# Modulation tiles in the mixing projections, and seven block products for the 512-token FFN

## What was changed

The 512-token FFN is made a fourth fast FFN: 20 of its 22 pairs become seven block products with halves of 256 tokens, 1680 matmuls of 256 columns in the place of 960 of 512, with five runs and output units in six parts of four instead of three parts of eight. In its runs GpSimd instead of VectorE makes the low parts of the three weight blocks of a pair that are no sums. Of the modulation tiles, 56 go to the projections of the two mixes (32 and 24, one or two behind each unit's copy on VectorE); the fast FFNs of 768 tokens keep 24 each (two at the start, two ahead of the first run, one a pair), and the 512-token FFN has none. The mix waits for its tiles before it goes on to the rotary and Fourier steps.

```diff
-MOD_PLAN = [(2, 4, 1, (5, 5, 6, 6)), (2, 2, 1, (4, 4, 4, 4)), (2, 2, 1, (4, 4, 4, 4))]
-MOD_FINISH = [[(0, 16, 64)], [(0, 64, 72), (1, 0, 32)], [(1, 32, 72)]]
+MOD_PLAN = [(2, 2, 1, (0, 0, 0, 0))] * 3 + [(0, 0, 0, (0, 0, 0, 0))]
+MOD_RANGE = [(16, 40), (40, 72), (72, 96), (96, 120), (120, 144), (144, 144)]
+MOD_FINISH = [[(0, 16, 40)], [(0, 40, 72)], [(1, 0, 24)], [(1, 24, 48)], [(1, 48, 72)], []]
...
+    JUNK2 = place("mod_products2", [P, D], BF16, a_t + 6144)
...
-    fast = [idx for idx, sub in enumerate(subs) if sub["kind"] == "ffn" and sub["T"] == T1]
+    fast = [idx for idx, sub in enumerate(subs) if sub["kind"] == "ffn"]
     for idx, sub in enumerate(subs):
         sub["fo"] = fast.index(idx) if idx in fast else None
+        sub["mods"], sub["finish"] = MOD_RANGE[idx], MOD_FINISH[idx]
...
+    def mix_mods(sub, j):
+
+        return 2 if sub["T"] == T1 or j < 8 else 1
+
+    def half_tokens(fo):
+
+        return subs[fast[fo]]["T"] // 2
+
+    def quarter(i, j, x, ht):
+
+        return H[:, x, 4 * i:4 * i + 4, ht * j:ht * j + ht]
...
+            def mix_loads(u, sub):
+
+                tiles = iter(range(*sub["mods"]))
+                w_load(u)
+                sp.wait_ge(erow_ready, sub["in"]["eh"] + 2)
+                for j in range(16):
+                    for _, t in zip(range(mix_mods(sub, j)), tiles):
+                        mod_load(t)
+                    w_load(u + j + 1)
+                w_loads(u + 17, 7)
...
-                elif idx == 1:
-                    w_loads(u, 24)
+                elif sub["kind"] == "mix":
+                    mix_loads(u, sub)
...
+            def run_lows(g):
+
+                for n, (m, p) in enumerate(ORDER):
+                    if m in PURE:
+                        pool.wait_ge(block_hi, PRODUCTS * g + n + 1)
+                        pool.tensor_tensor(w_block(n, 1), raw_half(g, p, *PURE[m]), w_block(n, 0).bitcast(F32),
+                                           ALU.subtract).then_inc(block_low_pure, 1)
...
                 for g in range(RUNS):
+                    if sub["T"] == SEQ:
+                        run_lows(RUNS * sub["fo"] + g)
                     low_parts(u, 4)
...
+                act.wait_ge(mod_used, sub["mods"][1])
                 for r in range(4):
...
-                if q + 3 < PRODUCTS:
+                if q + 3 < PRODUCTS and (half_tokens(g // RUNS) == T1 // 2 or ORDER[q + 3][0] in SUM_BANK):
                     n = q + 3
                     m, p = ORDER[n]
                     dve.wait_ge(block_hi, PRODUCTS * g + n + 1)
...
+                tiles = iter(range(*sub["mods"]))
                 for j in range(10):
                     dve.wait_ge(unit_done, u + j + 1)
...
                     ins.then_inc(psum_read, 1)
+                    mod_tiles(tiles, mix_mods(sub, j), JUNK2)
...
                     if j > 10:
                         value_rows(j - 1)
+                    if j < 16:
+                        mod_tiles(tiles, mix_mods(sub, j), JUNK2)
+                dve.wait_ge(mod_used, sub["mods"][1])
+                for done in sub["finish"]:
+                    finish_mods(*done)
...
                     for k in range(4):
                         for n_, (wp, xp) in enumerate(((0, 0), (0, 1), (1, 0))):
-                            ins = pe.matmul(bank(to, HT), w_block(n, wp)[:, k], moving(m, xp)[:, k], start=m in (1, 7, 2) and k == 0 and n_ == 0,
+                            ins = pe.matmul(bank(to, ht), w_block(n, wp)[:, k], moving(m, xp, ht)[:, k], start=m in (1, 7, 2) and k == 0 and n_ == 0,
                                             stop=k == 3 and n_ == 2, skip_group_check=True)
...
-        if (l, s) != (DEPTH - 1, 1):
-            us.extend([gate[0:2], up[0:2]])
-            us.extend(out_units_of(w2[f0 * P:(f0 + nf) * P], 2) for f0, nf in S_PARTS)
-            pairs.append(np.stack([gate[2:], up[2:]], 1))
-            return
-        for f0, nf in F_PARTS:
-            for f in range(f0, f0 + nf, 2):
-                us.extend([gate[f:f + 2], up[f:f + 2]])
-            us.append(out_units_of(w2[f0 * P:(f0 + nf) * P]))
+        us.extend([gate[0:2], up[0:2]])
+        us.extend(out_units_of(w2[f0 * P:(f0 + nf) * P], 2) for f0, nf in S_PARTS)
+        pairs.append(np.stack([gate[2:], up[2:]], 1))
```

More of the change, by code:

```diff
@@ L456, in head_cols, with normed, moving @@
         return COLS[0:R, x, i, 8 * g:8 * g + 8].unsqueeze(2).broadcast_to([R, 8, HD])
[L458 to L476, removed]
+    assert all(mod_plan_count(subs[x]["fo"]) == b_ - a_ for x, (a_, b_) in enumerate(MOD_RANGE[:len(subs)]) if subs[x]["fo"] in (0, 1, 2))
+    assert [a_ for a_, b_ in MOD_RANGE] == [MOD_FIRST] + [b_ for a_, b_ in MOD_RANGE[:-1]] and MOD_RANGE[-1][1] == DEPTH * MOD_TILES
+    def mix_mods(sub, j):
[4 more added lines that the diff above has]
+        return H[:, x, 4 * i:4 * i + 4, ht * j:ht * j + ht]
+    def normed(i, j, ht):
+        return VB[:, 4 * i:4 * i + 4, ht * j:ht * j + ht]
+    def moving(m, x, ht):
+        return {1: quarter(0, 0, x, ht), 2: quarter(1, 0, x, ht), 3: quarter(1, 1, x, ht), 4: quarter(0, 1, x, ht),
+                5: X12[:, 0, x, :, 0:ht], 6: X12[:, 1, x, :, 0:ht], 7: X3[:, x, :, 0:ht]}[m]
     def w_block(n, x):
@@ L581, in fast_loads @@
                 first, out0, per_pair, per_out = MOD_PLAN[fo]
-                tiles = iter(range(mod_first_of(fo), mod_first_of(fo + 1)))
+                tiles = iter(range(*sub["mods"]))
                 def mods(n):
@@ L788, in fast_ffn @@
                 T, l, s, fo = sub["T"], sub["l"], sub["s"], sub["fo"]
-                u, e = b["u"], b["e"] + 16
+                u, e, ht = b["u"], b["e"] + 16, T // 2
                 if fo == 2:
@@ L821, in fast_ffn @@
                     act.wait_ge(x_kept, 16 * fo)
-                hsum_high(X12[:, 0, 0], normed(0, 0), 1)
+                hsum_high(X12[:, 0, 0, :, 0:ht], normed(0, 0, ht), 1)
                 for j in range(2):
                     act.wait_ge(unit_done, u + j + 3)
-                    split_high(G4[:, 0, j], V[:, j, 0:T], e + j)
+                    split_high(G4[:, 0, j, 0:2 * ht], V[:, j, 0:T], e + j)
                     if j == 0:
-                        hsum_high(X12[:, 1, 0], normed(1, 1), 3)
-                hsum_high(X3[:, 0], normed(0, 1), 2)
-                hsum_high(quarter(0, 1, 0), normed(1, 0), 4)
+                        hsum_high(X12[:, 1, 0, :, 0:ht], normed(1, 1, ht), 3)
+                hsum_high(X3[:, 0, :, 0:ht], normed(0, 1, ht), 2)
+                hsum_high(quarter(0, 1, 0, ht), normed(1, 0, ht), 4)
                 u += 4
@@ L857, in fast_run @@
             def fast_run(g, u, sub):
-                base = PRODUCTS * g
+                base, ht = PRODUCTS * g, half_tokens(g // RUNS)
                 def block_high(n):
@@ L880, in kept @@
                         act.wait_ge(signal, free)
-                    act.activation(dst[:], bank(c_bank(p, "Q"), HT), ACT.Copy).then_inc(kept_ready, 1)
+                    act.activation(dst[:, 0:ht], bank(c_bank(p, "Q"), ht), ACT.Copy).then_inc(kept_ready, 1)
                 for q in range(-3, PRODUCTS + 4):
@@ L901, in fast_run @@
                             act.wait_ge(product_done, base + q)
-                            act.activation(TS[:, 0, HT:T1], bank(c_bank(p, "Q"), HT), ACT.Silu).then_inc(silu12_ready, 1)
+                            act.activation(TS[:, 0, ht:2 * ht], bank(c_bank(p, "Q"), ht), ACT.Silu).then_inc(silu12_ready, 1)
                     for p in range(RUN):
@@ L908, in fast_run @@
                                 act.wait_ge(pair_v, 2 * P_)
-                            act.activation(TS[:, 0, 0:HT], KEPT_A[:], ACT.Silu).then_inc(silu11_ready, 1)
+                            act.activation(TS[:, 0, 0:ht], KEPT_A[:, 0:ht], ACT.Silu).then_inc(silu11_ready, 1)
                         if q == AT[4, p] + 3:
                             act.wait_ge(pair_v, 2 * P_ + 2)
-                            act.activation(G4[:, 0, p], V[:, 0], ACT.Copy).then_inc(pair_hi, 1)
+                            act.activation(G4[:, 0, p, 0:2 * ht], V[:, 0, 0:2 * ht], ACT.Copy).then_inc(pair_hi, 1)
             def out_units(u):
@@ L1381, in last_half, with mod_half @@
                         y_diag(sub, 0)
-            def mod_half(t, c):
+            def mod_half(t, c, junk=JUNK):
                 d = t - MOD_FIRST
@@ L1388, in mod_half, with mod_tiles @@
                     dve.wait_ge(mod_used, MOD_FIRST + d)
-                dst = JUNK[:] if c == 0 else MODW[:, d % 2]
+                dst = junk[:] if c == 0 else MODW[:, d % 2]
                 return dve.scalar_tensor_tensor(dst, MODW[:, d % 2], 1.0, CBC[:, c], ALU.mult, ALU.mult, accum_out=MODS[:, t, c:c + 1])
-            def mod_tiles(tiles, n):
+            def mod_tiles(tiles, n, junk=JUNK):
                 for _, t in zip(range(n), tiles):
-                    mod_half(t, 0)
-                    mod_half(t, 1).then_inc(mod_used, 1)
+                    mod_half(t, 0, junk)
```

(47 more changed lines are left out.)

## What the kernel has to compute

```python
def first_block(x, c, ctx, c_ctx, w_mod, b_mod, ...):
    ...
    for layer in range(DEPTH):
        mod = (c_act @ w_mod[layer] + b_mod[layer]).reshape(b, 1, N_MOD, D_MODEL)
        mod_c = (cc_act @ w_mod[layer] + b_mod[layer]).reshape(N_MOD, D_MODEL)
        x, xc = hybrid_layer(x, xc, mod, mod_c, ...)
    return x

def swiglu(h, w1, w2):
    gate, up = jnp.split(h @ w1, 2, axis=-1)
    return (jax.nn.silu(gate) * up) @ w2

def ffn_sublayer(h, m, sub, g_pre, g_post, w1, w2):
    shift, scale, gate = mods_of(m, sub)
    y = swiglu(modulate(rms_norm(h, g_pre[sub]), shift, scale), w1, w2)
    return h + MACARON_WEIGHT * gate * rms_norm(y, g_post[sub])
```

## Baseline

| what | us |
|---|---|
| median of three runs | 3765.51 (3759.2 to 3771.49) |
| the profiled execution's own time | 3757.21 |
| span of its profile | 3755.4 |
| TensorE (PE) busy | 3530.5 (94%) |
| VectorE (DVE) busy | 2183.8 (58%) |
| ScalarE (ACT) busy | 1434.2 (38%) |
| GpSimd (POOL) busy | 721.5 (19%) |
| TensorE's mean granted clock | 0.966 of full speed |

### Its profile

The page is one execution under the profiler, slowest core; times in us unless marked ns, Lnnn a source line. Parts: engine busy times, 40 slices in busy tenths (PEclk is TensorE's granted clock), DMA queues, the critical chain, the costliest instruction groups (busy, mean ns, idle before and its releaser), DMA issues.

```text
span 3755.4 us, 52062 instructions
## 1 busy us (share of the span) xinstructions
PE 3530.5 (94%) x19855; PEld 3030.4 (81%) x19855; DVE 2183.8 (58%) x3395; ACT 1434.2 (38%) x2510; POOL 721.5 (19%) x299
## 2 busy tenths in 40 slices
PE   6899999988999999999999898899998999899998
PEld 4899997856789999789999676788878898589656
DVE  6888875167488888788887429421226462541134
ACT  4433333157353333543334317432234423221353
POOL 1111112200211111211111220244442232034202
PEclk9999999999999999999999998999998999799899
DMA  6333332110233332433333220123332222022101
GB/s 227 107 124 123 124 120 86 62 36 1 91 118 116 121 117 97 157 109 116 113 113 119 82 70 17 46 90 100 96 95 68 62 79 68 1 73 90 62 1 56
DMA packets 94531, 333.55 MB, mean 89 GB/s; under 512 B 12272, under 2 KB 14576, under 8 KB 93424
## 3 DMA queue, kind: packets, MB, share of 16 engines
q1 hardware_dynamic: 91248, 316.28, 25.5%
q10 hardware_dynamic: 3072, 14.40, 1.0%
HBM read 322.12 MB, written 8.52 MB: 88 GB/s over the span
## 4 chain that ended last, share of the span: by engine, by line
PE 60%; issue 23%; POOL 6%; DVE 6%; ACT 3%; DMA 2%; SPq 0%; POOLq 0%; DVEq 0%; ACTq 0%
PE psum L2348 21%; PE psum L2227 14%; PE psum L2207 13%; POOL w_parts L668 6%; PE psum L2652 1%; PE psum L2668 1%; PE psum L2262 1%; PE psum L2677 1%; PE psum L2450 1%; PE psum L2121 1%; DMA mod_ring<-modw_dram 1%; PE psum L2424 1%; DVE normed L1302 1%; PE psum L2556 1%; DVE mod_products L1390 0%
## 5 line engine op out<-in xcount | busy, mean ns | idle before, releaser
L668 POOL TENSOR_TENSOR w_parts<-w_raw,w_parts 128x1024 fp32r<-128x1024 f32 x289 | 702.5, 2432 | 2929.2 <-ACT w_parts L708 2916.8
L2207 PE MATMUL psum<-h_parts,w_parts 128*128 128x264 f32 (+1 forms) x5712 | 958.2, 330 | 46.8 <-issue 11.8
L2207 PEld LDWEIGHTS psum<-h_parts,w_parts 128*128 128x128 f32 x5712 | 855.4, 191 | 144.4 <-issue 44.6
L708 ACT ACTIVATE w_parts<-w_raw 128x1024 fp32r<-128x1024 f32 x283 | 300.1, 1061 | 1123.7 <-PE psum L2207 722.5
L2227 PE MATMUL psum<-w_parts,hidden_parts 128*128 128x512 f32 x2904 | 668.3, 391 | 16.5 <-DVE hidden_parts L1262 9.6
L2227 PEld LDWEIGHTS psum<-w_parts,hidden_parts 128*128 128x128 f32 x2904 | 544.6, 188 | 135.6 <-issue 14.6
L2348 PE MATMUL psum<-h_parts,w_parts 128*128 128x384 f32 x2880 | 531.6, 336 | 16.4 <-ACT y_tok L855 14.1
L2348 PEld LDWEIGHTS psum<-h_parts,w_parts 128*128 128x128 f32 x2880 | 505.4, 189 | 20.0 <-issue 17.0
L874 ACT ACTIVATE w_parts<-psum 128x512 fp32r<-128x512 f32 x240 | 143.7, 599 | 367.9 <-PE psum L2348 147.9
L2348 PE MATMUL psum<-h_sums,w_parts 128*128 128x384 f32 x1440 | 268.9, 334 | 0.0
L2348 PEld LDWEIGHTS psum<-h_sums,w_parts 128*128 128x128 f32 x1440 | 251.3, 188 | 0.0
(11 more groups left out here) (352 smaller groups left out, 4121.1 us busy)
## 6 DMA issues: line engine op xcount, KB each, us to landing
w_raw<-wu_dram SPq DMA_DIRECT2D x295, 512.0 KB, 3.6
mod_ring<-modw_dram SPq DMA_DIRECT2D x128, 512.0 KB, 4.4
w_raw_pairs<-wg_dram SPq DMA_DIRECT2D x120, 512.0 KB, 3.7
kept_dram<-resid SPq DMA_DIRECT2D x2, 3136.0 KB, 9.9
resid<-kept_dram SPq DMA_DIRECT2D x16, 392.0 KB, 5.8
na_bias<-rpb_dram ACTq DMA_DIRECT2D x6, 896.0 KB, 4.7
four_dft<-four_dram ACTq DMA_DIRECT2D x2, 2048.0 KB, 8.1
mod_first_k<-modw_dram SPq DMA_DIRECT2D x7, 512.0 KB, 10.0
```

The lines of the kernel that those rows point to most:

```text
L668: pool.tensor_tensor(SPL[:, s % 2, 1], RAW[:, s % 2], SPL[:, s % 2, 0].bitcast(F32), ALU.subtract).then_inc(w_split, 1)
L708: act.activation(SPL[:, u % 2, 0], RAW[:, u % 2], ACT.Copy).then_inc(w_hi, 1)
L2207: ins = pe.matmul(PS[:, pair, PSO[a]:PSO[a] + z - a], w[:, wp, k], src[:, xp, k, t0 + a:t0 + z], start=k == 0 and n_ == 0, stop=k == KT - ...
```

## Timing with the edit

Slower: a run takes 0.51% more time than it did.

The changed kernel takes 3781.10 us (median of 20 runs, 3769.26 to 3785.86) against 3760.52 us of the kernel before (20 runs): a ratio of 1.0051, 95% interval [1.0044, 1.0058], half a per cent slower. Its profiled execution took 3776.34 us, the span of the profile is 3774.5 us.

What follows compares the result with a forecast made beforehand. TensorE was taken to bound the kernel wherever the change acts. The FFN's gain of about 12 us and the move's cost of about 7 us sum to minus 5 us on 3765.5 us: 3760 us predicted, range 3737 to 3785.

Steps and rivals of the forecast that it cites:

- the first part: 512-token FFN: 20 us less from block products, 8 us of joints and entry against it, a gain of about 12 us.
- The second: Moved modulation tiles: plus 7 us in first mix, plus 8 in second, minus 5 and perhaps 3 more in first FFN.
- The fewer columns: 512-token FFN: 1680 products of 256 columns at 118 ns, 198 us, replace 960 of 512 columns, 219 us: 20 us less.
- the joints and the entry: 512-token FFN: five hand-overs to output units at 1 us each, 3 us at the entry for block sums, 8 us together.
- The way to slower that the prediction named: Shorter products leave VectorE and ScalarE behind, some 1.5 us a pair; the 20 us are gone, 3785 us; slower had chance 0.25.

## Looking back

### Why the prediction was wrong

It forecast 3760 us, 5 us less than the 3765.5 us then measured for the kernel before, from two parts: 12 us less in the 512-token FFN and 7 us more for the moved tiles. The change made the kernel 20 us slower (3781.1 against 3760.5 us). The sign of the first part was wrong: that FFN took 11 us more. The second came out near the forecast. The main cause is that the shortened products waited for raw weights: with a fourth buffer for them, and nothing else changed, the kernel took 3769.0 us, 12 us less. The other place that can be mended by itself is the end of the two mixes: with the tiles behind their last projections placed earlier the kernel took 3766.6 us, 13 to 14.5 us less. The two gains add up to more than the loss; the kernel with both was not run.

**The fewer columns came in.** The forecast was 20 us, from 118 ns a product of 256 columns. Block products follow each other at 1.44 us for 12 matmuls (2483.05, 2484.49 us), 120 ns each: 140 x 1.44 = 202 us against 960 x 0.228 = 219 us, 17 us less.

**The step that failed: waits were put down for the joints and the entry, 8 us together, and none for the runs between them.** (A run is four pairs of weight units, 28 block products, and a joint is its hand-over to the output units.) The sum has no term for them and doesn't ask how long, in microseconds, the products last that are left when a raw buffer comes free. In the program a raw buffer comes free when the weights three units back are split. The load then takes its own time: 3.6 us in the median of all 160 loads of the changed kernel, 3.7 us in the kernel before, which has only the 768-token ones. In the runs of this FFN TensorE waited 15.6 us in the changed kernel, and 5.5 us with the fourth buffer. One round on the timeline of all engines in the changed kernel:

```profile
2563.01 1.30 POOL L703 TENSOR_TENSOR w_parts<-w_raw_pairs,w_parts 128x512 fp32r<-128x512 f32 x1 [2.95 <-ACT w_parts L902]
...
2564.38 0.33 SPq L569 DMA_DIRECT2D w_raw_pairs<-wg_dram  x1
...
2567.74 0.70 DVE L1552 TENSOR_TENSOR psum<-w_raw_pairs 128x512 f32<-128x512 f32 x1 [2.66 <-DMA w_raw_pairs<-wg_dram]
...
2568.53 0.60 ACT L902 ACTIVATE w_parts<-psum 128x512 fp32r<-128x512 f32 x1 [2.52 <-DVE psum L1552]
...
2570.97 1.31 PE L2386 MATMUL psum<-h_parts,w_parts 128*128 128x256 f32 x9 [1.54 <-ACT kept_m L909]
```

GpSimd's split ends at 2564.31 us, the load is issued at 2564.38, VectorE has waited for it and forms the pair's first difference at 2567.74, and the cast, the splits and the products that hang on it follow: TensorE stands 1.54 us at 2570.97. The last row names ScalarE, since its copy ended last; the first link is the load. From release to stalled product are 6.7 us, and TensorE had work for 5.1 of them. With products of 384 columns (2.08 us instead of 1.44) the same number of products would have lasted 7.4 us by this estimate; in the first FFN of the changed kernel, which has these, TensorE waits nowhere in the runs behind their first product (100 to 560 us). The windows of the runs with the four groups of output units between them (stretch, length, then us busy of TensorE, its weight loads, VectorE, ScalarE and GpSimd with their instructions, granted clock, DMA share, GB/s), changed kernel and then four buffers:

```profile
2481.50:2795.00 313.50, 294.27 (x2064) 274.97 (x2064) 199.03 (x305) 136.34 (x276) 119.11 (x76) 1.00 0.28 93
```

```profile
2482.90:2785.00 302.10, 293.04 (x2068) 275.06 (x2069) 198.66 (x307) 139.51 (x277) 118.72 (x77) 1.00 0.29 95
```

The products (202 us) and four groups at 21.9 us (2526.80 to 2548.69 us) fill 289 us of either; 24 us are lost in the first and 13 us in the second. That is a buffer's worth of 11 us in this stretch, and 12.1 us in the measured time.

**Joints and entry** (the entry is the stretch ahead of the first run). The forecast of 1 us a joint was about right (0.73 us each, for GpSimd's low part). The entry was forecast at 3 us and shows waits of 4.1, 1.3 and 2.0 us, the longest for VectorE's split of the hidden rows behind the block sums; the first output units then ran slowly (7.32 us for 24 matmuls that take 5.5 us elsewhere, at a granted clock of 0.77). The whole FFN took 385.4 instead of 374.3 us, 11 us more where 12 less were forecast. The 23 us between are the waits in the runs (15.6 us), the entry (6 us more than forecast) and the columns (3 us less gained), less 1 us at the joints. With four buffers the FFN took 372.3 us, so the fourth buffer turns its loss into a gain of 2 us and not into the forecast 12.

**The way to slower that the prediction named**, VectorE and ScalarE left behind by some 1.5 us a pair, has the place and not the cause. Its price doesn't agree with itself either: 1.5 us for each of 20 pairs are 30 us and not 20. The waits in the runs were 15.6 us, 0.8 us a pair. That VectorE and ScalarE fall behind can explain a third of it at most: with one more buffer and no less work for them two thirds of these waits went, and with GpSimd's splits put on VectorE as well the time stayed at 3781.8 us.

**The tiles.** The forecast was 7 us more: 7 and 8 us lost in the mixes, 8 us gained in the first FFN. With the tiles moved and the 512-token FFN put back the kernel took 10.5 us more than before, [6.8, 13.9] by the interval; on the timeline of the changed kernel the difference ahead of the 512-token FFN is 7.1 us. The first FFN gained 11.2 us, since with fewer tiles the waits of 0.9 us between runs and output units went as well as 6 of the 8.7 us ahead of the first run, and the first twelve matmuls behind that wait took 2.32 instead of 3.68 us. The mixes lost 6.1 and 8.8 us up to the rotary step, nearly as forecast: in the first all of it is the longer wait at the end, in the second 4.2 us are that wait and 4.6 us were lost in the projections, 3.2 us of them in a wait for a weight unit. What was left out is what comes after a wait. The granted clock, changed kernel, in the 10 us of each rotary step, and below it the kernel before (columns as above):

```profile
745.00:755.00 10.00, 8.81 (x18) 4.06 (x19) 8.18 (x17) 0.00 (x0) 0.00 (x0) 0.78 0.00 0
...
2232.00:2242.00 10.00, 10.00 (x18) 4.10 (x18) 8.03 (x13) 0.18 (x1) 0.00 (x0) 0.72 0.07 27
```

```profile
745.00:755.00 10.00, 8.56 (x41) 5.70 (x40) 5.15 (x7) 1.06 (x1) 2.35 (x1) 1.00 0.24 79
...
2226.00:2232.00 6.00, 5.49 (x13) 2.54 (x14) 4.55 (x8) 0.00 (x0) 1.89 (x1) 1.00 0.26 87
```

The eight matmuls of the step took 5.25 and 6.59 us behind waits of 7.32 and 4.96 us, and 3.70 us behind waits of about 1 us in the kernel before and in the one with the tiles placed early. So the tail cost the wait and up to 3 us behind it.

**What stays open.** Both remedies together were not tried. Nor was the wait of 3.2 us for a weight unit in the second mix, whose load is issued behind tile loads in the same DMA queue, measured by itself; that the tile loads cause it is not shown. The waits of 7.4 us at the entry of the 512-token FFN were not tested either, nor the 5.5 us that are left in its runs with four buffers.

### What to carry to other kernels

When the work behind a prefetch gets shorter, count its distance again in microseconds: a depth of three buffers that hid a load of 3.4 us behind products of 2.08 us didn't hide it behind products of 1.44 us, and one more buffer gave 12 us back. Work that is moved into an idle engine can be free in the middle of a stage and not at its end: in the middle of the first mix VectorE was 47 of 50 us busy and TensorE lost nothing, but the eight of 56 tiles that stood behind the last units of the two mixes cost some 13 us. Where a row names the engine that ended last, follow the chain past it: here the row said ScalarE, and the cause was a load.

### What the hardware showed

A modulation tile's instruction took 1.21 us alone and 3.35 us beside a GpSimd split, which in turn took 3.40 instead of 2.40 us. At the end of the second mix of the changed kernel, all engines; the first row is the slow instruction's own form one tile earlier, with GpSimd idle:

```profile
2223.82 1.21 DVE L1419 SCALAR_TENSOR_TENSOR mod_ring<-mod_ring,cond_rows 128x1024 f32<-128x1024 f32 x1
...
2226.53 1.22 DVE L1419 SCALAR_TENSOR_TENSOR mod_products<-mod_ring,cond_rows 128x1024 bf16<-128x1024 f32 x1
2226.54 3.40 POOL L686 TENSOR_TENSOR w_parts<-w_raw,w_parts 128x1024 fp32r<-128x1024 f32 x1 [3.73 <-ACT w_parts L736]
...
2227.67 3.35 DVE L1419 SCALAR_TENSOR_TENSOR mod_ring<-mod_ring,cond_rows 128x1024 f32<-128x1024 f32 x1
...
2230.96 0.68 DVE L1664 COPY v_tok<-psum 128x512 f32<-128x512 f32 x1
2231.56 0.19 DVE L1430 TENSOR_TENSOR mods<-mods,const 128x48 f32<-128x48 f32 x1
2231.69 6.59 PE L2411 MATMUL psum<-qk,const 128*128 128x512 f32 x8 [4.96 <-DVE v_tok L1664]
```

VectorE's first instruction started 10 ns ahead, GpSimd's lasted 1 us longer than alone, and VectorE's second ended only after GpSimd was done: one waits out the other. So a tile of 2.4 us took 4.5 us just where the mix waited for it. The Trainium skill states such a rule, in "SBUF — State Buffer", section "SBUF: two separate sides": a VectorE instruction with two inputs in SBUF and a GpSimd instruction that reads SBUF share a pair of ports; the one that starts first holds it for its whole length, and the other one blocks. This trace agrees, with 1.21 and 3.35 us for the same work.
